# Where the chunks of a query tile's projection stand between the turnings of an attention step

### Which function is being tuned?

```
def swa_prompt(h, w_in, w_out, sinks):
    q, k, v = swa_project(h, w_in)            # h @ w_in, split
    ...                                       # blocks of 128 queries, 256 keys each
    o = swa_attend(q, k_ctx, v_ctx, q_pos, k_pos, sinks)
    return o @ w_out, ...

def swa_attend(q, k, v, q_pos, k_pos, sinks):
    s = einsum(q, k) * HEAD_DIM ** -0.5 - slopes * dist   # masked to the window
    m = maximum(max(s), sink)
    p = exp(s - m)
    denom = sum(p) + exp(sink - m)
    return einsum((p / denom).astype(v.dtype), v)
```

### Which lines change?

The chunks 4 to 7 of a tile, in its late step, are laid two, one and one at the three places, where they were laid three, one and none.

```diff
     for (kind, m), (early, late) in room.items():
         parts = [(early, i) for i in ((0, 0, 2, 2) if early < 0 else (0, 0, 1, 2))]
-        parts += [(late, i) for i in (0, 0, 0, 1)]
+        parts += [(late, i) for i in (0, 0, 1, 2)]
         for c, at in enumerate(parts):
             out.setdefault(at, []).append((kind, m, c))
```

### Where does the old version spend its time?

The page is one execution under the profiler, slowest core; times in us unless marked ns, Lnnn a source line. Parts: engine busy times, 40 slices in busy tenths (PEclk is TensorE's granted clock), DMA queues, the critical chain, the costliest instruction groups (busy, mean ns, idle before and its releaser), DMA issues.

```text
span 1301.2 us, 23232 instructions
## 1 busy us (share of the span) xinstructions
PE 1264.8 (97%) x9444; PEld 1219.0 (94%) x9444; DVE 840.7 (65%) x1359; ACT 533.8 (41%) x950; POOL 488.0 (38%) x252
## 2 busy tenths in 40 slices
PE   9999999899999999999999999899999999999997
PEld 8888899899999999998889999799999999999996
DVE  5766757982288516858447778678981388428754
ACT  5565645452155414543023354224452255315531
POOL 1000034343344333446565544275333444334440
PEclk9999999999999999999999999899999999999998
DMA  9411111132122222233232333123223222222222
GB/s 325 159 34 50 50 66 66 65 98 98 65 98 98 98 82 82 98 98 115 81 104 80 122 126 109 62 66 114 68 96 98 65 97 98 97 65 98 98 82 73
DMA packets 37610, 121.83 MB, mean 94 GB/s; under 512 B 5649, under 2 KB 9681, under 8 KB 36065
## 3 DMA queue, kind: packets, MB, share of 16 engines
q1 hardware_dynamic: 33680, 107.01, 24.9%
q10 hardware_dynamic: 3824, 13.34, 2.8%
HBM read 112.86 MB, written 9.44 MB: 94 GB/s over the span
## 4 chain that ended last, share of the span: by engine, by line
PE 88%; issue 4%; DVE 4%; ACT 2%; POOL 2%; DMA 1%; SPq 0%; POOLq 0%; ACTq 0%; DVEq 0%
PE ps L662 28%; PE ps L664 27%; PE ps L663 27%; POOL wlo L612 1%; PE ps L791 1%; PE ps L838 1%; PE ps L814 1%; PE ps L1120 1%; ACT whi L2085 1%; PE ps L1127 1%; DMA wst<-w_blocks_in 1%; DVE S L1831 1%; DVE acc L1254 1%; DVE ring_sum L1513 0%; PE ps L1111 0%
## 5 line engine op out<-in xcount | busy, mean ns | idle before, releaser
L612 POOL TENSOR_TENSOR wlo<-wst,whi 128x1024 fp32r<-128x1024 f32 x101 | 252.0, 2495 | 357.7 <-ACT whi L2085 354.9
L662 PE MATMUL ps<-hid,whi 128*128 128x288 f32 x704 | 209.8, 298 | 3.8 <-POOL wlo L612 2.9
L662 PE MATMUL ps<-xhi,whi 128*128 128x288 f32 x688 | 208.6, 303 | 1.1 <-DVE wlo L1330 0.7
L663 PE MATMUL ps<-hid,whi 128*128 128x288 f32 x704 | 209.0, 297 | 0.0
L664 PE MATMUL ps<-hid,wlo 128*128 128x288 f32 x704 | 208.7, 296 | 0.0
L663 PE MATMUL ps<-xlo,whi 128*128 128x288 f32 x688 | 202.9, 295 | 0.0
L664 PE MATMUL ps<-xhi,wlo 128*128 128x288 f32 x688 | 202.3, 294 | 0.0
L621 POOL TENSOR_TENSOR wlo<-wst,whi 128x512 fp32r<-128x512 f32 x72 | 105.1, 1463 | 202.8 <-ACT whi L2147 202.8
L2085 ACT ACTIVATE whi<-wst 128x1024 fp32r<-128x1024 f32 x66 | 69.9, 1059 | 170.7 <-PE ps L664 170.7
L662 PEld LDWEIGHTS ps<-hid,whi 128*128 128x128 f32 x704 | 133.3, 189 | 5.7 <-POOL wlo L612 4.3
L662 PEld LDWEIGHTS ps<-xhi,whi 128*128 128x128 f32 x688 | 128.9, 187 | 9.6 <-issue 8.3
(11 more groups left out here) (279 smaller groups left out, 3063.7 us busy)
## 6 DMA issues: line engine op xcount, KB each, us to landing
wst<-w_blocks_in SPq DMA_DIRECT2D x188, 512.0 KB, 3.5
S<-s_in ACTq DMA_DIRECT2D x4, 1024.0 KB, 4.9
s_sample_out<-S ACTq DMA_DIRECT2D x4, 1024.0 KB, 4.3
bias<-bias_in SPq DMA_DIRECT2D x1, 2048.0 KB, 11.1
y_out<-x SPq DMA_DIRECT2D x14, 144.0 KB, 1.8
x<-x_in SPq DMA_DIRECT2D x4, 288.0 KB, 6.8
x<-x_in ACTq DMA_DIRECT2D x4, 288.0 KB, 6.5
ktx<-ktx_in SPq DMA_DIRECT2D x1, 1024.0 KB, 12.8
```

The source lines that it names most:

```text
L612: nc.gpsimd.tensor_tensor(wlo[:, n % RING, :], wst[:, slot, :], raw(whi[:, n % RING, :]), ALU.subtract).then_inc(w_split, 1)
L662: mm(out, stat[0], mov[0], start=start, stop=False, skip_group_check=skip)
L663: mm(out, stat[0], mov[1], start=False, stop=False, skip_group_check=skip)
```

### How fast was the old version?

| what | value |
|---|---|
| median of 3 runs | 1303.29 us (1303.15 to 1303.53) |
| the profiled execution's own time | 1302.98 us |
| its span in the trace | 1301.2 us |
| PE (TensorE matmul) busy | 1264.8 us, 97% |
| DVE (VectorE) busy | 840.7 us, 65% |
| ACT (ScalarE) busy | 533.8 us, 41% |
| POOL (GpSimd) busy | 488.0 us, 38% |

### What did the forecast say?

The prediction took TensorE to bound the stage and the later ones: 1303.3 us, less 4.7 us saved in six even steps, plus 0.4 us of new waits, gives 1299.0 us, range 1298.0 to 1300.9 us.

### Faster or slower?

About level: a run takes 0.39% less time than it did.

| what | before | after |
|---|---|---|
| median, first comparison (6 and 6 runs) | 1303.41 us (1302.07 to 1304.48) | 1297.78 us (1297.58 to 1299.66) |
| ratio, 95% interval | | 0.9961 [0.9948, 0.9974] |
| the profiled execution's own time | 1302.98 us | 1299.66 us |
| its span in the trace | 1301.2 us | 1297.8 us |
| PE busy | 1264.8 us, 97% | 1265.7 us, 98% |

What follows compares the result with a forecast made beforehand.

Steps and rivals of the forecast that it cites:

- The chunk's saving: Six even attention steps: moving one 0.80 us chunk behind the second turning saves 0.78 us each, 4.7 us in all.
- Probabilities ready 0.80 us earlier: Turnings of the even steps: their probabilities must be ready 0.80 us earlier, and were taken to be.
- The new wait for VectorE's read of the finished tile: Next scores of tiles 1, 2 and 3: later 0.76 us read adds 0.1 to 0.2 us each, 0.4 us in all.
- the seventh tile's late step: Taken for a sample step with one turning and a chunk already behind it: no change there.
- The sum: Whole kernel: 1303.3 - 4.7 + 0.4 = 1299.0 us, expected to reach the end as later stages are TensorE-bound too.
- The other side: VectorE's later read holds TensorE some 0.85 us at all seven tiles: 1303.3 - 4.1 + 6.0 = 1305.2 us; slower 0.03.

### Why was the prediction right, and where its sizes were off?

**The main cause.** TensorE no longer stands still while ScalarE copies the turned probabilities out of PSUM: in six of the seven late steps (a late step, the prediction's even step, holds the last four of a query tile's eight chunks) a chunk of the projection now runs during that copy. The values' waits went from 4.1 us to none, and the attention from 80.99 to 76.73 us. With the chunk taken from the same place but laid between the turnings, the first turning came as early as with the change, yet the six waits of 0.69 us stayed and the time was that of before (ratio 0.9997 [0.9988, 1.0006]). With two chunks behind the last turning both turnings came another 0.8 us earlier, and the late step took the 4.96 us that it takes with the change. So it is work during the copy that counts; turnings that come earlier gain nothing by themselves.

**The chunk's saving, forecast 0.78 us in each of six steps.** It rested on the observation that from the last turning to the values the late step, without a chunk, took as long as the odd step ahead of it, with a chunk inside (1.29 and 1.31 us). Measured: 0.77, 0.77 and 0.76 us in the steps of tiles 4, 6 and 7, where no scores ask at once for the finished tile. The wait's own 0.69 us would have been too low a price: a chunk among others costs 0.80 us, and that is what left the run ahead of the first turning.

**Probabilities ready 0.80 us earlier, taken for granted.** They were: no wait of a turning shows, and with two chunks behind the last turning, where the turnings come another 0.8 us earlier, the step still took 4.96 us.

**The new wait for VectorE's read of the finished tile, forecast 0.1 to 0.2 us at three tiles, 0.4 us in all.** The steps of tiles 1, 2 and 3 gained 0.65 us instead of 0.77: 0.12 us each, 0.36 us. The size came out with some luck. The prediction let the values cover the read with 0.88 us, the recorded length of their matmuls; what they cover is the distance from their start to that of the scores, 0.80 us where nothing waits. Against it the read starts 0.11 us behind the values, takes 0.76 us, and the scores follow 0.05 us later: 0.92 us. So the cover was 0.08 us too large, and the hand-overs, 0.16 us measured, stand in it with 0.22 to 0.32 us (0.76 us and they, less 0.88 us, make its 0.1 to 0.2 us): two errors that nearly cancel.

In the first of the three, one detail differs in the first trace of the change, in its timelines of TensorE, ScalarE and VectorE:

```profile
54.74 0.60 PE L814 MATMUL ps<-ident,SC 128*128 128x128 f32 x4
...
56.17 0.88 PE L838 MATMUL ps<-PTs,V 128*64 128x128 f32 x12
56.98 0.93 PE L791 MATMUL ps<-KT,QT 64*128 64x128 f32 x8
```

```profile
55.28 0.36 ACT L2063 ACTIVATE PTs<-ps 128x256 f32<-128x256 f32 x1
55.54 0.58 ACT L2061 ACTIVATE PTs<-ps 128x512 f32<-128x512 f32 x1
```

```profile
56.17 0.76 DVE L1278 SCALAR_TENSOR_TENSOR QT<-ps,rbc 128x576 f32<-128x576 f32 x1 [1.12 <-PE ps L664]
```

Here ScalarE makes both copies back to back, as it had come late out of the exponentials, and the second ends at 56.12: the values start 1.43 us behind the turning instead of 1.32. It costs nothing, because VectorE's read, which waits for the chunk and not for the values, ends at 56.93, and the scores start 0.05 us behind it, as in the other two steps. In all three it is the read that sets the 4.96 us; in a second trace of the same kernel the first step's values come 1.32 us behind the turning, and it takes 4.96 us too.

**A misnamed step.** The prediction spoke of "the seventh tile's late step" as a sample step in which nothing happens. It is that of tile 5; that of tile 7 is one of the six that gained. The count of six was right, and the sample step moved by 0.04 us.

**The sum, forecast 1303.3 - 4.7 + 0.4 = 1299.0 us.** The mechanism and the size of the change held, 4.3 us forecast and 4.26 us in the traces, and it reached the end: behind the attention the two executions take 1170.1 us each. The median of the first comparison, 1297.78 us, nevertheless lies 0.2 us below the lower end of the range (1298.0 us), a difference of 5.6 us to before. The term that was mis-sized is the start of the sum: it took the rest of the program for the same in every execution. A second measurement of the same kernel gave 1298.98 us against 1302.67 us, 3.7 us apart. Sorted by the mean granted clock of TensorE that each run lists, at 0.990 five runs of before have a median of 1303.36 us and four of the change 1299.13 us (4.2 us apart), at 0.992 and 0.993 four of each have 1302.01 and 1297.67 us (4.3 us apart); the runs of before are those of the second measurement, those of the change of both. At 0.991 the runs scatter more: six of before lie from 1301.76 to 1303.38 us and three of the change from 1297.80 to 1299.11 us, with medians 3.4 us apart. So at like clocks the difference is 3.4 to 4.3 us and nowhere 5.6; the first comparison's six runs of the change had three at 0.992 or 0.993. The clocks of its six runs of before are not recorded, so this mixture is the likely reason for the surplus, not a shown one.

The other side, VectorE's later read holding TensorE for 0.85 us at all seven tiles (1305.2 us), did not come: at three tiles the read is covered but for 0.12 us by the values, and at the other four no scores ask for it at once.

### What carries over to other kernels?

Where one engine hands a result to another and takes it back, read how long the first stands still between the hand-over and the return (0.69 us here), and lay one independent piece of work of at least that length exactly there (a chunk, 0.80 us). More bought nothing (two chunks gave the same 4.96 us step), and the same piece laid just ahead of the hand-over, between the two turnings, bought nothing either (5.61 us, as before). A step of the same loop that already has work there and shows no wait gives a good price: its 1.31 us from hand-over to return was the time after the change (1.32 us) within 0.01 us. The Trainium skill, Perfetto Trace Analysis, section "Optimization Strategy", advises to look for the gaps of the most-contended engine and for what will end each; this trace agrees, as its one row of 4.1 us in six waits led to the gain of 4.26 us. The copy that ended those waits became neither shorter nor sooner after its turning (0.60 and 0.63 to 0.64 us); the gap was filled. When a piece is moved to the end of its group, look for who reads the finished group, as that read moves with it (0.12 us at three tiles here).

### What did the runs show of the hardware?

The granted clock of TensorE is not the same from one execution to the next, and differences in the third digit go with as much as a third of this change's worth: for the kernel before, 1303.36 us at a mean of 0.990 and 1302.01 us at 0.993. One of the places where traces differ is this. The kernel before, in stretches of time (columns: length, PE busy and its instructions, granted clock, DMA share, GB/s):

```profile
928.00:931.00 3.00, 3.00 (x25) 1.00 0.00 0
931.00:934.00 3.00, 1.05 (x8) 1.00 0.00 0
934.00:937.00 3.00, 2.93 (x16) 0.70 0.00 0
937.00:940.00 3.00, 3.00 (x19) 0.73 0.44 124
```

The same stretches with the late step's chunks laid two, two and none at its three places:

```profile
928.00:931.00 3.00, 3.00 (x25) 1.00 0.00 0
931.00:934.00 3.00, 0.98 (x8) 1.00 0.00 0
934.00:937.00 3.00, 2.66 (x20) 1.00 0.00 0
937.00:940.00 3.00, 2.28 (x17) 1.00 0.48 175
```

In both, TensorE had been busy from 915 us on and then stood still for 2.0 us. In the one trace the clock fell behind it, to 1.2 GHz (granted 0.50 from 936 to 938 us), and was back at 2.4 GHz from 939 us on; 0.70 and 0.73 are means over both levels. In the other it stayed at 2.4 GHz; the same program of that stretch, both times. In the three other traces (two of the change, one with two chunks behind the last turning) TensorE stands still for the same 2.0 us, and the clock falls to 0.50 as well. What decides it no run here shows. Nor is it the only place: from 825 to 850 us the mean is 0.86 before and 0.93 with the chunks laid two, two and none.

Equal granted clocks do not make equal times either: the six runs of before at 0.991 spread over 1.6 us. A change of less than half a per cent is therefore best read from the trace between two fixed points, with the runs beside it.
